# mLSTM heads 1 to 3: GpSimd's first key product behind the page term, and VectorE's key sums behind its splits

**Profile.** How to read it: one execution, slowest core, us unless ns; L and a number is a source line. 1 busy time by engine, 2 the same in 40 slices (tenths; PEclk the granted TensorE clock), 3 DMA queues, 4 the chain that set the end, 5 groups by cost and what they waited for, 6 DMA issues and landing times.

```text
span 1327.3 us, 21155 instructions
## 1 busy us (share of the span) xinstructions
PE 1224.7 (92%) x7621; PEld 1028.5 (77%) x7621; DVE 841.8 (63%) x1096; ACT 472.4 (36%) x873; POOL 389.5 (29%) x261
## 2 busy tenths in 40 slices
PE   5896899999999986899999998899999998999997
PEld 4895667777778666899999997687888886568886
DVE  5859987999994635869796994443444435333211
ACT  6525535546556731132322314313222222321211
POOL 2476533534430015557566651000000000000000
PEclk9998989999999988999999989889999998999999
DMA  8775576685662626556566543945565562555220
GB/s 292 232 233 183 158 264 215 211 270 172 227 210 89 153 99 190 184 196 187 169 200 223 175 127 95 285 151 187 175 189 185 180 222 102 194 160 160 64 64 32
DMA packets 201018, 235.71 MB, mean 178 GB/s; under 512 B 13763, under 2 KB 122514, under 8 KB 200906
## 3 DMA queue, kind: packets, MB, share of 16 engines
q1 hardware_dynamic: 195282, 218.18, 52.3%
q0 software_dynamic: 5632, 16.18, 3.3%
HBM read 213.78 MB, written 20.63 MB: 177 GB/s over the span
## 4 chain that ended last, share of the span: by engine, by line
PE 66%; DVE 10%; issue 10%; DMA 6%; ACT 3%; SPq 3%; POOL 2%; DVEq 0%; POOLq 0%; ACTq 0%
PE bank L163 22%; PE bank L2681 13%; PE bank L417 12%; PE bank L2386 4%; PE bank L1120 2%; PE bank L1153 2%; POOL bp_keys L2253 1%; PE bank L1138 1%; DVE cp_page_z L2259 1%; DMA bp_keys<-cache_sb_k 1%; DMA ring<-w_in 1%; PE bank L1637 1%; PE bank L1688 1%; PE bank L1620 1%; PE bank L2695 1%
## 5 line engine op out<-in xcount | busy, mean ns | idle before, releaser
L163 PE MATMUL bank<-xh,w_hi 128*128 128x344 f32 x864 | 290.8, 337 | 11.1 <-DVE w_lo L151 10.7
L163 PE MATMUL bank<-xh,w_lo 128*128 128x344 f32 x864 | 280.0, 324 | 0.0
L163 PE MATMUL bank<-xl,w_hi 128*128 128x344 f32 x864 | 280.0, 324 | 0.0
L2253 POOL TENSOR_TENSOR ring<-ring,cp_q 128x1024 f32<-128x1024 f32 x64 | 166.5, 2627 | 125.0 <-DMA ring<-cache_sb_k 124.8
L2253 POOL TENSOR_TENSOR bp_keys<-bp_keys,bp_q 128x1024 f32<-128x1024 f32 x64 | 168.8, 2658 | 108.0 <-DMA bp_keys<-cache_sb_k 107.8
L163 PEld LDWEIGHTS bank<-xh,w_hi 128*128 128x128 f32 x864 | 166.6, 193 | 41.9 <-issue 27.0
L163 PEld LDWEIGHTS bank<-xl,w_hi 128*128 128x128 f32 x864 | 166.5, 193 | 1.2 <-issue 1.0
L163 PEld LDWEIGHTS bank<-xh,w_lo 128*128 128x128 f32 x864 | 166.0, 192 | 0.0
L417 PE MATMUL bank<-xh,w_hi 128*128 128x344 f32 x408 | 135.3, 332 | 2.7 <-DVE mix_cols L1015 1.6
L417 PE MATMUL bank<-xh,w_lo 128*128 128x344 f32 x408 | 132.2, 324 | 0.0
L417 PE MATMUL bank<-xl,w_hi 128*128 128x344 f32 x408 | 131.9, 323 | 0.0
(11 more groups left out here) (368 smaller groups left out, 2043.0 us busy)
## 6 DMA issues: line engine op xcount, KB each, us to landing
ring<-cache_sb_k SPq DMA_DIRECT2D x128, 256.0 KB, 3.9
cp_values<-cache_sb_v SPq DMA_DIRECT2D x128, 256.0 KB, 4.3
bp_keys<-cache_sb_k SPq DMA_DIRECT2D x128, 256.0 KB, 4.5
dp_values<-cache_sb_v SPq DMA_DIRECT2D x128, 256.0 KB, 3.7
ring<-w_in SPq DMA_DIRECT2D x36, 512.0 KB, 6.4
o_raw<-w_out SPq DMA_DIRECT2D x8, 1024.0 KB, 6.3
c_w_raw<-w_in SPq DMA_DIRECT2D x15, 512.0 KB, 5.7
o_mix<-mix SPq DMA_DIRECT2D x7, 1024.0 KB, 6.3
```

The lines of the kernel that those rows point to most:

```text
L163: last = self.nc.tensor.matmul(self.bank(j, c), w[:, j % 2, k, :], x[:, k, c * CH:(c + 1) * CH], start=(k == 0 and n == 0), stop=(k == KT ...
L2253: self.nc.gpsimd.tensor_tensor(self.keys[:, s], self.keys[:, s], q, ALU.mult).then_inc(self.scaled.sem, 1)
```

**Old kernel.**

- median of 3 runs: 1328.86 us (1327.57 to 1330.83)
- profiled execution: 1329.01 us, span 1327.3 us
- TensorE busy, 573.7 to 648.5 us (head 1): 73.46 of 74.80 us
- TensorE busy, 648.5 to 723.7 us (head 2): 73.11 of 75.20 us
- TensorE busy, 723.7 to 798.0 us (head 3): 72.37 of 74.30 us
- TensorE's wait for the states C in head 0: 2.9 us
- GpSimd's product of a pair, median: 2.40 us
- VectorE's sum of a pair, median: 1.21 us
- VectorE's `w_col` sum of 8 columns, head 0 and head 1: 0.17 and 2.37 us

**Computes.**

```python
def mlstm_step(carry, inp):                    # one chunk of 128 tokens
    C, n, m = carry
    ...
    S = einsum('bthd,bshd->bhts', qc, kc) * w_intra
    num = einsum('bhts,bshv->bthv', S, vc) + einsum('bthd,bhdv->bthv', qc, C) * w_inter
    ...
    C_new = w_old * C + einsum('bhs,bshd,bshv->bhdv', w_s, kc, vc)

def stick_breaking(q, k, v):                   # for a sample: one query, all pages
    z = einsum('bqhd,bshd->bhqs', qi, kf) * Dh ** -0.5 + bias
    l1mb = where(mask, log_sigmoid(-z), 0.0)
    after = lax.cumsum(l1mb, axis=3, reverse=True) - l1mb
    A = where(mask, exp(log_sigmoid(z) + after), 0.0)
    return einsum('bhqs,bshd->bqhd', A, vf)
```

**Modification.** For heads 1 to 3, GpSimd's product of pair 0 waits until VectorE has made the page term of the sample before (`L_ready`). VectorE sums pairs 0 to 3 behind the split of slice Q and the exponents instead of ahead of them, and pairs 4 to 6 behind the split of slice O instead of ahead of `kw_tok`. Head 0 keeps its order.

```diff
@@ vector @@
                 mixed_rows(i - 1)
                 paged.softplus(dve, i - 1)
-            reduce_keys(i, 0, 4)
+            if i == 0:
+                reduce_keys(i, 0, 4)
             split(i, Q_)
             if i:
                 paged.exponents(dve, i - 1)
-            if i:
-                reduce_keys(i, 4, 7)
+                reduce_keys(i, 0, 4)
             dve.wait_ge(w_ready.sem, w_ready.at(i, 1))
 ...
             split(i, O_)
-            if i == 0:
-                reduce_keys(i, 4, 7)
+            reduce_keys(i, 4, 7)
             nc.vector.tensor_tensor(k_new[:], kT[:, T:NT], new_row(i, 0), ALU.mult).then_inc(k_new_ready.sem, 1)
@@ gpsimd @@
             for r in range(paged.PAIRS):
+                if r == 0 and i:
+                    pool.wait_ge(paged.L_ready.sem, paged.L_ready.at(i - 1, 1))
                 if r == 4 and i:
                     store_rows(i - 1)
                 paged.multiply_keys(pool, i, r)
```

**Effect.** Slower: a run takes 2.3% more time than it did.

The changed kernel takes 1358.84 us (1352.76 to 1364.96, 4 runs) against 1328.21 us (1324.99 to 1330.83, 4 runs): ratio 1.0232, 95% interval 1.0179 to 1.0285. It is slower by 30.6 us at the medians. The profiled execution is the slowest of the four: 1364.96 us, span 1363.2 us.

A forecast was written before the change was run, and what follows sets the result against it. TensorE was taken to bound heads 1 to 3; 3 x (4.5 + 3) us for the late O slice and states, less 2.3 for the page-term wait, gave +20 us: 1349 us, between 1335 and 1363.

The forecast's parts named there:

- The bound: Heads 1 to 3: TensorE bounds; its three waits, 5.3 us in all, are nearly all a better order can return.
- The page term: Heads 1 to 3: holding GpSimd's products back brings it forward about 3 us, removing TensorE's 2.3 us wait.
- The late O slice: Heads 1 to 3: O slice issued near 601 us instead of 594.2, 4.5 us of TensorE stall a head.
- The states: Heads 1 to 3: pairs 8 to 10 load later, so states C come later, costing 3 us a head.

**Why the prediction was right, and which of its terms were off.**

The main cause of the loss is a weight slice that comes too late. With the change, the loads of key pairs 4 to 6 wait for the sums of pairs 0 to 2, which come behind the exponents and the delayed products; the O slice stands behind them in the one sync queue and is issued 32.1 us after the start of head 1 instead of 22.5; ScalarE splits it ahead of `w_col`; and TensorE stands 20.2 us over three heads at the turn of v, which waits for `kw_tok`, the keys scaled by `w_col`. (The start of a head is here the sums of squares that TensorE makes near the end of the head before.) With only the O slice moved ahead of those loads, the changed kernel took 1336.96 us instead of 1358.84, and that wait was gone.

- **The bound.** The prediction said that TensorE's idle time in these heads (5.3 us) was nearly all that a better order could give. It counted three waits; its rows show four, in three places. The change did remove the wait for the page term, 2.3 us of it. The bound held: the gain was that small, and any delay of TensorE came straight into the time.
- **The page term.** It was to come about 3 us earlier. Counted from the start of head 1, L, the page term, was done at 14.2 us instead of 17.0: 2.8 us. The `w_col` sum beside it took 0.17 us again.
- **The late O slice.** Right in its mechanism, too small in size: 4.5 us of stall a head were forecast and 6.7 measured, 6.2 in head 1. Head 1 itself began 1.5 us later in this run, so both are counted from its start. The forecast had the exponents and the four products end together at 24.3 us, the load issued at 29.3 and `kw_tok` started at 37.8. Measured were 25.4 for the exponents and 25.1 for the products, which took 2.70 us each where 2.4 was taken; 32.1 for the load, 6.7 us behind the exponents where 5 were taken; and 39.3 for `kw_tok`, only 7.25 us behind the load where 8.4 were taken from head 0.
- **The states.** The forecast took 3 us a head for the late C. The waits were 4.2 us for C and 5.5 us for `C_new` over three heads; the kernel before had 1.7 us for `C_new` there. That is 8.0 us more, against 9 forecast, and the nearness is in part luck: C, whose wait of 2.9 us in head 0 the forecast went by, cost 1.4 us a head, and the rest is the wait for `C_new`, which the forecast did not price. With the sums of pairs 4 to 6 put back ahead of `kw_tok`, the wait for C was gone, 3.7 us for `C_new` stayed, and the kernel took 1350.54 us.
- **The clock.** No term of the sum held it, and this is the step that failed. Matmuls of 344 columns start 0.29 us apart while the clock is at 0.50 and 0.16 us at 1.00. In head 1, 4.4 us at 0.50 behind the wait for `kw_tok` cost about 2 us, and ten microseconds at 0.66 behind the wait for `C_new` (some 6.8 us of them at half speed) about 3; in the kernel before, the clock was 1.00 all through this head. Three heads grew by 37.7 us in the profiled execution: the waits by 24.6, and the same 1,444 matmuls kept TensorE busy 13.2 us longer. It worked 33.2 us of the three heads at 0.50, against some 6.6 before; by the two spacings that lost about 15 us against 3, so about 12 of the 13.2 us (an estimate; no run held the clock at one level). With the O slice loaded early the wait for `kw_tok` was gone and the clock stayed at 1.00 for the first 66 us of head 1, so the low clock there came with the wait.

So +20 us was forecast and +30.6 us measured, within the range but in its upper part. The terms above are read from the slowest of four executions, in which the whole span grew by 35.9 us. There the stalls for `kw_tok` came out 6.7 us above the forecast and the clock some 12 us, the states 1.0 us below. That the time fell within the range is owed to its width of 14 us to either side, not to a complete sum.

Both parts of the change lose alone. GpSimd's wait alone took 1345.52 us: VectorE's sums, still first, now wait for late products, the exponents behind them end late, and TensorE stands 19.0 us at the turn of k. The new order alone took 1345.58 us: the products are early, so the O slice costs TensorE only 4.1 us, but the states come late (11.5 us of waits) and the page term is late as before. So the new order spares GpSimd's wait the late exponents; that the two together lose 30.6 us, less than the sum of 17.5 and 17.6, agrees with it, but runs of each kernel spread over 8 to 14 us, so the difference of 4.5 us is not clear of noise. How the total would split with the clock held at one level is left open.

**What to carry to other kernels.**

When an operation is moved back, ask which loads wait for the buffers that it frees, and what stands behind those loads in the same queue: here a sum that no one needed soon held up a weight slice that TensorE needed at once. A load that waits for no buffer of that ring belongs ahead of those that do; moved so, it gave back 21.9 us here. Where TensorE is nearly full, a better order can give back little more than its idle time, and a new stall can cost more than its length: here 24.6 us of new waits came with 13.2 us of slower matmuls. It need not be so much: with GpSimd's wait alone, the three heads grew by 17.6 us, 15.4 us of it idle time and 2.2 us of slower matmuls.

**What the runs showed of the hardware that was not expected.**

VectorE's split of a slice, 128 x 1,024 from two inputs, took 7.55 us in the run with GpSimd's wait alone, against 1.22 us undisturbed. GpSimd's timeline at that place:

```profile
594.13 0.61 POOL L2058 DMA_DIRECT2D mix<-mix_cols  x1
594.76 7.05 POOL L2255 TENSOR_TENSOR bp_keys<-bp_keys,bp_q 128x1024 f32<-128x1024 f32 x3
```

The three products run from 594.76 to 601.81 us, the split from 595.36 to 602.91: it ended 1.1 us behind the third, about its own length. By this VectorE stood through all three, not through one; the record has no time at which its own work began. The Trainium skill, "SBUF — State Buffer", section "Who interferes with whom", says that a VectorE instruction with two SBUF inputs contends with a GpSimd instruction that reads SBUF. The Trainium skill, "SBUF — State Buffer", section "SBUF: two separate sides", says that whichever of the two starts first holds the shared ports for the whole instruction and the other is blocked fully. The trace agrees in that the product started first and the split looks held and not slowed by a share; here the hold went on over three back-to-back instructions, 7.05 us. The sums of pairs, with one input, kept their 1.22 us beside the products.
